# Sixteen gate tiles between the key and value tiles of a decoder step

## The chip, the cores and the metric

The kernel runs on all eight cores of one Trainium2 chip, as one launch. Each core is a NeuronCore with TensorE (matmuls, PE in the profile), VectorE (DVE), ScalarE (ACT), GpSimd (POOL) and SyncE (SP, which here only issues transfers). The metric is the device time of the slowest core in microseconds, and the time of a kernel is the median of its runs.

## What is computed

One step of a hybrid decoder layer over a prompt of 512 tokens and eight sample tokens, all in fp32. Three mixers run on the same normalised input, are weighted by sigmoid gates, and are followed by a squared-ReLU MLP:

```python
def in_projection(h, norm_g, w_in, b_gate):
    xn = rmsnorm(h, norm_g)
    parts = jnp.split(xn @ w_in, SPLIT_POINTS, axis=-1)
    gates = tuple(jax.nn.sigmoid(parts[9 + i] + b_gate[i]) for i in range(N_BRANCH))
    return parts[0:3], parts[3:6], parts[6:9], gates
...
def merge_and_mlp(h, gates, y_a, y_b, y_c, w_out, norm_mlp_g, w_up, w_down):
    mixed = gates[0] * y_a + gates[1] * y_b + gates[2] * y_c
    h = h + mixed @ w_out
    hn = rmsnorm(h, norm_mlp_g)
    return h + jnp.square(jax.nn.relu(hn @ w_up)) @ w_down
```

Mixer A is a gated depthwise convolution of width 3. Mixer B is stick-breaking attention (no softmax; each weight is a sigmoid times the product of what later keys left over). Mixer C is dilated window attention in three head groups. The sample tokens attend to 16 cached pages of 128 keys and values, which a page table names, and to cached windows, which are also shifted into the outputs.

## The kernel before

**Tokens.** Each core owns 64 prompt tokens (every eighth) and one sample token, padded to W = 66 columns. Keys and values of mixers B and C are needed for all 512 tokens, so every core computes those for the whole prompt; everything else is computed for its own 66 columns.

**Weights as tiles.** All weights come in 148 tiles of 128 x 1,024 words (0.52 MB), two to a load. The list TILES, filled by `cut`, is the order in which they are loaded and multiplied. The kinds are sk, sv (keys, values of B), dk, dv (of C; chunk 0 for the whole prompt, chunk 1 for own tokens), sq, dq (queries), cc, ch, cb (convolution), g0, g1, g2 (gates, two halves of 512 columns each, four tiles to a half), a, b, c (the mixers' output products), out, up and down. A ring of RING = 6 pairs holds them: SyncE issues pair n once tile 2n - 11 has been multiplied.

**fp32 in three passes.** A weight tile is split in two parts: ScalarE copies the rounded high part (`make_high`, four tiles ahead, five buffers), VectorE subtracts it from the tile for the low part (`make_low`, three tiles ahead), and TensorE multiplies high x high, high x low and low x high in the fast fp32r format. The last of a chunk's four tiles is mostly left whole and multiplied in plain fp32. A whole-prompt tile (sk, sv, dk, dv) keeps TensorE busy several times as long as an own-token tile.

**The order of the rest.** Everything but the projections is a stage in a hand-written list, STAGES: (t, name, n) puts stage `name` after tile t, and t + 0.5 puts it inside the whole-prompt tile t, after its first half. Each engine walks the same tiles in order, and in each first the tile's own work and then the stages that it has a part in, so a stage that waits on an engine holds all that stands behind it there. In the names of the stages, sz, pe, st and so are the stick-breaking steps per head pair (logits and softplus; weights; transpose; sum), dz, doff, dt, do and dred the same for the sample token over the gathered pages, ks the sums of the sample's own keys and values, tq, tdq, tdk, dvs the transposes of queries and keys, lx, ln, lt, lo the dilated softmax (logits, normalisation, transpose, sum), sl, sln, slt, slo the same for the sample, conv the convolution, split_* the splitting of mixer outputs. A name with a trailing underscore, or with e, is the reading part of another engine.

**PSUM.** The eight banks are four rings: M (two banks) for own-token tiles, B (four) for whole-prompt tiles, and for the small stages once these are through, R (one) for the small stages before, and Z (one) for the sample's page products. `open_bank` makes TensorE wait until the bank's last use has been read. With one bank in R each stage on it waits for the readers of the stage before. `so` has two readers' copies:

```python
def stick_out(t):
    src = await_bank(act, f"so{t}")
    for e in range(2):
        copy(osb[rows_of(e), t, 0:OWN], src[rows_of(e), HD * e:HD * e + OWN]).then_inc(taken(f"so{t}"), 1)
```

**Where the tiles stand.** Before, tiles 8 to 29 are sv, dk and dv in alternation with single dq, dk and dv tiles of own tokens; tiles 30 to 41 are the convolution's, 42 to 65 are all 24 gate tiles (g0, g1, g2 with two halves each), 66 to 75 the mixers' products, 76 on out, up and down. The dilated softmax runs beside the gate tiles. KV_END is the tile after the last dv tile.

**The other queues.** GpSimd gathers the pages into a buffer of two halves, four gathers to a chunk (0 to 3 keys, 4 to 7 values); from chunk 2 on a chunk waits until the chunk that held its half has been multiplied (`kv_used`). Between them it issues 14 window copies from DRAM to DRAM, each after a tile number. SyncE issues, among the weight pairs, the gates' bias rows (brow), token rows, attention bias, cached windows (vwin) and the results' stores; ScalarE's queue issues later, selhd, sbias and kwin at the start. A gate half is added to its bias by VectorE into a small buffer gate_in and goes from there through ScalarE's tanh.

Of the kernel before, what the change touches and what calls it, by code (L numbers as in the profile page):

```python
# [11 lines left out]
I32 = mybir.dt.int32  # L12
ALU = mybir.AluOpType
# [13 lines left out]
NG = 3  # L27
# [44 lines left out]
for _kind, _own in (("sv", [("dq", 0, COLS, k) for k in range(0, KC, 2)]),  # L72
                    ("dk", [("dq", 1, REST, 0), ("dq", 1, REST, 4), ("dk", 1, REST, 0), ("dk", 1, REST, 4)]),
                    ("dv", [("dv", 1, REST, 0), ("dv", 1, REST, 4)])):
    for _i, _k in enumerate(range(0, KC, 2)):
        cut(_kind, 0, KC, row_blocks=(_k,))
        if _i < len(_own):
            _own_kind, _chunk, _width, _own_k = _own[_i]
            cut(_own_kind, _chunk, KC, _width, (_own_k,))
for _t in range(4):  # L80
    cut("cc", _t, KC, P)
    cut("ch", _t, KC, P)
for _t in range(4):
    cut("cb", _t, KC, P)
for _b in range(3):
    for _n in range(2):
        cut(f"g{_b}", _n, KC)
# [15 lines left out]
WARM_UP = 17  # L103
SQUARES = 4
# [65 lines left out]
def on_scalar(key):  # L170
# [7 lines left out]
STAGES = [(6, "ks", 0), (7, "ks_", 0), (7, "ok", 0), (13, "ks", 1), (13, "ks_", 1), (21, "ks", 2), (21, "ks_", 2), (25, "ok", 1),  # L178
          (27, "ks", 3), (27, "ks_", 3)]
STAGES += [(STAT_STEP + 0.5, "stat", 0), (8, "tq", 0), (10.5, "dz", 0), (10, "sz", 0), (12.5, "dz", 1), (12, "sz", 1),  # L180
# [70 lines left out]
def decoder_step(nc, x, o):  # L251
    ctx = ExitStack()
    with ctx:
# [57 lines left out]
        put("ahead_of_vwin", [P, 3 * D])  # L311
        vwin = put("vwin", [P, NG, 2 * P])
# [13 lines left out]
        tg = kv_of()("tg", [W, 3, D])  # L326
# [9 lines left out]
        convv = put("convv", [P, 3 * W])  # L336
        brow = [put(f"brow{b}", [W, D]) for b in range(2)]
        put = slots_of()
        put("ahead_of_bias2", [P, 10 + 2 * KC, 2, W])
        brow.append(put("brow2", [W, D]))  # L340


# [1572 lines left out]
```

## Time and profile before

| | |
|---|---|
| median of 3 runs | 350.89 us (350.7 to 350.9) |
| the profiled execution | 350.68 us |
| its span on the slowest core (core 0) | 348.9 us; other cores 345.8 to 348.6 |
| TensorE busy | 336.5 us (96%) |
| VectorE, ScalarE, GpSimd busy | 243.7, 191.1, 46.9 us |
| DMA moved | 98.10 MB, mean 281 GB/s |

The span runs from the first to the last instruction on a core. TensorE's busy time is modelled: matmuls overlap, so one that takes 0.39 us may be followed by the next after less. A plain fp32 matmul appears as two records.

### The profile page before, as it was taken

The numbers are of one execution on the slowest core, as the hardware profiler recorded it, in microseconds if no ns is written. First come the engines' busy times: TensorE is split into PE (matmuls) and PEld (weight loads), VectorE is DVE, ScalarE is ACT, GpSimd is POOL, SyncE is SP. The second block draws the span as 40 slices with busy tenths as digits, with TensorE's granted clock in tenths as the row PEclk, the third lists the DMA queues.
The fourth block names the chain that finished last, engine by engine and source line by source line (L and its number), as shares of the span: only waits on it lengthen the run. The fifth ranks groups of instructions, "written<-read, shape, count | busy, mean of one in ns | idle before, by whom it ended". The sixth has DMA issues, their size and how long they took to land.

```text
span 348.9 us, 4958 instructions; the slowest of 8 cores (345.8 to 348.9 us)
## 1 busy us (share of the span) xinstructions
PE 336.5 (96%) x1877; PEld 239.0 (69%) x1881; DVE 243.7 (70%) x330; ACT 191.1 (55%) x292; POOL 46.9 (13%) x62
## 2 busy tenths in 40 slices
PE   7799999999999999999999999989999999999993
PEld 7677667677989888899855654444545454656992
DVE  0689793458859662576989567897778776968662
ACT  2779543455474452454169555743566647766531
POOL 3007401437310273010000000000000000000000
PEclk9899999999999999999999999999999999999999
DMA  7999896786997579779999889999999999999931
GB/s 199 338 326 319 274 278 228 187 286 174 254 282 253 181 250 300 245 217 251 325 346 319 271 302 320 343 321 326 349 342 334 349 332 348 341 333 341 302 127 31
DMA packets 18365, 98.10 MB, mean 281 GB/s; under 512 B 2955, under 2 KB 3287, under 8 KB 9237
## 3 DMA queue, kind: packets, MB, share of 16 engines
q1 hardware_dynamic: 13973, 83.38, 72.7%
q0 software_dynamic: 3776, 13.89, 13.7%
q10 hardware_dynamic: 592, 0.51, 0.5%
q8 instruction: 15, 0.25, 0.3%
q14 instruction: 9, 0.07, 0.1%
HBM read 96.82 MB, written 6.44 MB: 296 GB/s over the span
## 4 chain that ended last, share of the span: by engine, by line
PE 82%; DVE 9%; issue 3%; ACT 3%; DMA 2%; DVEq 0%; ACTq 0%
PE bankM L1371 49%; PE bankB L1371 25%; DVE rlow L1001 4%; PE bankR L1371 3%; PE bankZ L1371 3%; DMA ring<-in_w_dram 2%; ACT whi L678 1%; PE bankB L1374 1%; PE bankR L1374 1%; DVE mtmp L1004 1%; DVE lg L1004 1%; DVE mix L1001 1%; DVE convt L1001 1%; DVE lstat L1262 1%; DVE convy L1001 0%
## 5 line engine op out<-in xcount | busy, mean ns | idle before, releaser
L1001 DVE TENSOR_TENSOR rlow<-ring,whi 128x1024 fp32r<-128x1024 f32 (+1 forms) x124 | 143.9, 1181 | 41.3 <-ACT whi L678 40.4
L678 ACT ACTIVATE whi<-ring 128x1024 fp32r<-128x1024 f32 (+1 forms) x124 | 122.1, 1018 | 34.4 <-DMA ring<-in_w_dram 23.4
L1371 PE MATMUL bankM<-whi,xm 128*66 128x512 f32 (+1 forms) x132 | 42.2, 383 | 0.0
L1371 PE MATMUL bankM<-whi,hids 128*66 128x256 f32 (+1 forms) x168 | 38.9, 324 | 0.0
L1371 PE MATMUL bankM<-whi,hgs 128*66 128x512 f32 x96 | 35.4, 422 | 0.1
L1371 PE MATMUL bankB<-xsh,whi 128*128 128x512 f32 (+1 forms) x64 | 25.4, 397 | 2.9 <-DVE xsl L1004 2.9
L1371 PE MATMUL bankM<-rlow,hids 128*66 128x256 f32 (+1 forms) x84 | 26.7, 318 | 0.0
L1371 PE MATMUL bankB<-whi,xsh 128*128 128x256 f32 (+1 forms) x72 | 26.3, 365 | 0.0
L1371 PEld LDWEIGHTS bankM<-whi,hids 128*66 128x66 f32 x168 | 21.9, 136 | 5.8 <-issue 0.6
L1371 PEld LDWEIGHTS bankM<-whi,xm 128*66 128x66 f32 x132 | 17.8, 136 | 11.8 <-issue 2.9
L1371 PE MATMUL bankB<-rlow,xsh 128*128 128x256 f32 (+1 forms) x72 | 24.8, 344 | 0.0
L1371 PE MATMUL bankB<-whi,xsl 128*128 128x256 f32 (+1 forms) x72 | 24.7, 344 | 0.0
L618 POOL DMA_INDIRECT kv<-in_kpool_dram,offs x16 | 18.1, 1131 | 46.1 <-DVE offs L1087 22.1
L1371 PE MATMUL bankB<-xsh,rlow 128*128 128x512 f32 (+1 forms) x64 | 24.2, 378 | 0.0
L1371 PE MATMUL bankB<-xsl,whi 128*128 128x512 f32 (+1 forms) x64 | 24.2, 378 | 0.0
L1371 PE MATMUL bankM<-rlow,xm 128*66 128x512 f32 (+1 forms) x66 | 23.8, 361 | 0.0
L1371 PE MATMUL bankM<-xm,whi 128*128 128x396 f32 (+1 forms) x72 | 21.1, 356 | 0.0
L618 POOL DMA_INDIRECT kv<-in_vpool_dram,offs x16 | 18.4, 1148 | 18.8 <-PE bankZ L1371 14.8
L1371 PEld LDWEIGHTS bankM<-whi,hgs 128*66 128x66 f32 x96 | 13.2, 137 | 10.6 <-issue 2.6
L1371 PE MATMUL bankM<-rlow,hgs 128*66 128x512 f32 x48 | 18.9, 393 | 0.0
L1371 PE MATMUL bankM<-ring,xw 128*66 128x512 f32 (+1 forms) x44 | 18.3, 537 | 0.0
L1371 PE MATMUL bankM<-xm,rlow 128*128 128x198 f32 (+1 forms) x72 | 17.6, 250 | 0.0
(267 smaller groups left out, 546.3 us busy)
## 6 DMA issues: line engine op xcount, KB each, us to landing
ring<-in_w_dram SPq DMA_DIRECT2D x71, 1024.0 KB, 7.7
ring<-in_w_dram SPq DMA_DIRECT2D x6, 512.0 KB, 8.9
xr<-in_x_dram SPq DMA_DIRECT2D x8, 257.0 KB, 10.0
out_win_k_dram<-in_win_k_dram POOLq DMA_DIRECT2D x3, 534.0 KB, 6.6
out_win_v_dram<-in_win_v_dram POOLq DMA_DIRECT2D x3, 534.0 KB, 8.1
brow<-in_bgate_dram SPq DMA_DIRECT2D x3, 264.0 KB
bias<-in_bias_dram SPq DMA_DIRECT2D x1, 704.0 KB, 16.5
out_win_k_dram<-in_win_k_dram POOLq DMA_DIRECT2D x1, 445.0 KB, 7.6
```

What stands on the lines that cost most here:

```text
L618: nc.gpsimd.indirect_dma_start(out=kv[:, n % 2, j, :], out_offset=None, in_=x["kpool" if n < 4 else "vpool"], in_offset=bass.IndirectOffse ...
L678: return nc.scalar.activation(out, in_, ACT.Copy, **kw)
L1001: return nc.vector.tensor_tensor(out, a, b, op)
L1004: return nc.vector.scalar_tensor_tensor(out, a, scalar, b, op0, op1)
L1262: nc.vector.tensor_reduce(lstat[:, jp, 0:1], lg[:, jp, :], AX.X, ALU.max, negate=True).then_inc(l_max, 1)
L1371: return nc.tensor.matmul(out, lhsT, rhs, start=start, stop=stop, **kw)
L1374: return nc.tensor.transpose(out, in_, ident[0:rows, 0:rows])
```

## The change

The tile order in the key and value stretch becomes groups of one whole-prompt tile and two own-token tiles: dq's tiles and the sixteen tiles of g0 and g1 stand there, and the own-token tiles of dk and dv follow behind. KV_END goes from 30 to 42, the convolution from tiles 30 to 41 to tiles 46 to 57, and of the gates only g2's eight tiles (58 to 65) stay where they were. From tile 58 on the order is as before.

All stages are put to new places. The stick-breaking stages spread out over the longer stretch. doff stands directly behind so 0 in the same half-step of tile 23. The sample's value products do 0 to do 3 go to tiles 26, 28, 34 and 37. The dilated softmax (lx to slo) runs at tiles 49 to 60, beside the convolution; sl is read one stage after it is written, where it was two.

The gates' bias rows are loaded where the gates will lie (`gates`, `last_gate`), VectorE adds to them in place and ScalarE takes the tanh in place; the tanh of g0 and g1 becomes a stage at tiles 60 to 63. kwin shares the pages' memory and is loaded by SyncE behind the last gather's use, as are sbias and selhd later on. GpSimd's window copies come after other tile numbers: eight of them at tiles 31 to 41.

```diff
@@ -69,22 +69,23 @@
 REST = NG * GH * HD - COLS
-for _kind, _own in (("sv", [("dq", 0, COLS, k) for k in range(0, KC, 2)]),
-                    ("dk", [("dq", 1, REST, 0), ("dq", 1, REST, 4), ("dk", 1, REST, 0), ("dk", 1, REST, 4)]),
-                    ("dv", [("dv", 1, REST, 0), ("dv", 1, REST, 4)])):
+BESIDE = {"sv": (("dq", 0, COLS), ("g0", 0, COLS)), "dk": (("g0", 1, COLS), ("g1", 0, COLS)),
+          "dv": (("g1", 1, COLS), ("dq", 1, REST))}
+for _kind, _chunks in BESIDE.items():
+    _own = [(kind, chunk, width, k) for kind, chunk, width in _chunks for k in range(0, KC, KC * P // width)]
     for _i, _k in enumerate(range(0, KC, 2)):
         cut(_kind, 0, KC, row_blocks=(_k,))
-        if _i < len(_own):
-            _own_kind, _chunk, _width, _own_k = _own[_i]
+        for _own_kind, _chunk, _width, _own_k in _own[2 * _i:2 * _i + 2]:
             cut(_own_kind, _chunk, KC, _width, (_own_k,))
+for _kind in ("dk", "dv"):
+    cut(_kind, 1, KC, REST)
 for _t in range(4):
...
     cut("cb", _t, KC, P)
-for _b in range(3):
-    for _n in range(2):
-        cut(f"g{_b}", _n, KC)
+for _n in range(2):
+    cut("g2", _n, KC)
 for _n in range(2):
...
@@ -175,20 +177,21 @@
 STAT_STEP = 3
-STAGES = [(6, "ks", 0), (7, "ks_", 0), (7, "ok", 0), (13, "ks", 1), (13, "ks_", 1), (21, "ks", 2), (21, "ks_", 2), (25, "ok", 1),
-          (27, "ks", 3), (27, "ks_", 3)]
-STAGES += [(STAT_STEP + 0.5, "stat", 0), (8, "tq", 0), (10.5, "dz", 0), (10, "sz", 0), (12.5, "dz", 1), (12, "sz", 1),
-           (12, "pe", 0), (14.5, "dz", 2), (14, "st", 0), (14, "st_", 0), (14, "pe", 1), (14, "dz", 3), (16.5, "dz_", 0),
-           (16, "st", 1), (16, "st_", 1), (18.5, "so", 0), (18.5, "so_", 0), (18, "sz", 2), (20.5, "doff", 0),
-           (20.5, "doff_", 0), (20, "pe", 2), (22.5, "so", 1), (22.5, "so_", 1), (22, "dt", 0), (22, "dt_", 0),
-           (24.5, "sz", 3), (24, "st", 2), (24, "st_", 2), (24, "pe", 3), (24, "do", 0), (26.5, "so", 2), (26.5, "so_", 2),
-           (26, "st", 3), (26, "st_", 3), (26, "do", 1), (28.5, "so", 3), (28.5, "so_", 3), (28, "do", 2), (29, "do", 3),
-           (29, "do_", 0), (30, "dred", 0), (31, "dred_", 0)]
-STAGES += [(30, "tdq", 0), (31, "tdq_", 0), (31, "tdq", 1), (32, "tdq_", 1), (32, "tdk", 0), (33, "tdk_", 0), (34, "dvs", 0), (35, "dvs_", 0)]
-STAGES += [(41, "lx", 0), (42, "lx_", 0), (43, "lxe", 0), (43, "lx", 1), (44, "lx_", 1), (45, "ln", 0), (45, "lxe", 1), (46, "sl", 0),
-           (47, "ln", 1), (47, "lt", 0), (48, "lt_", 0), (48, "sl_", 0), (49, "sle", 0), (49, "lt", 1), (50, "lt_", 1), (50, "sln", 0),
-           (52, "slt", 0), (52, "lo", 0), (53, "slt_", 0), (53, "lo_", 0), (54, "slo", 0), (55, "slo_", 0), (56, "split_sb", 0),
-           (58, "split_dil", 0)]
+STAGES = [(6, "ks", 0), (7, "ks_", 0), (7, "ok", 0), (18, "ks", 1), (18, "ks_", 1), (30, "ks", 2), (30, "ks_", 2), (32, "ok", 1),
+          (41, "ks", 3), (41, "ks_", 3)]
+STAGES += [(STAT_STEP + 0.5, "stat", 0), (8, "tq", 0), (11.5, "dz", 0), (11, "sz", 0), (14.5, "dz", 1), (14, "sz", 1),
+           (14, "pe", 0), (17.5, "dz", 2), (17, "st", 0), (17, "st_", 0), (17, "pe", 1), (17, "dz", 3), (20.5, "dz_", 0),
+           (20, "st", 1), (20, "st_", 1), (23.5, "so", 0), (23.5, "so_", 0), (23.5, "doff", 0), (23.5, "doff_", 0),
+           (23, "sz", 2), (25, "dt", 0), (25, "dt_", 0), (26, "pe", 2), (26, "do", 0), (29.5, "so", 1), (29.5, "so_", 1),
+           (28, "do", 1), (32.5, "sz", 3), (32, "st", 2), (32, "st_", 2), (32, "pe", 3), (34, "do", 2), (35.5, "so", 2), (35.5, "so_", 2),
+           (35, "st", 3), (35, "st_", 3), (38.5, "so", 3), (38.5, "so_", 3), (37, "do", 3),
+           (37, "do_", 0), (39, "dred", 0), (40, "dred_", 0)]
+STAGES += [(42, "tdq", 0), (43, "tdq_", 0), (43, "tdq", 1), (44, "tdq_", 1), (45, "tdk", 0), (46, "tdk_", 0), (47, "dvs", 0), (48, "dvs_", 0)]
+STAGES += [(49, "lx", 0), (50, "lx_", 0), (51, "lxe", 0), (50, "lx", 1), (51, "lx_", 1), (52, "ln", 0), (52, "lxe", 1), (53, "sl", 0),
+           (53, "ln", 1), (53, "lt", 0), (54, "lt_", 0), (54, "sl_", 0), (55, "sle", 0), (55, "lt", 1), (56, "lt_", 1), (56, "sln", 0),
+           (57, "slt", 0), (57, "lo", 0), (58, "slt_", 0), (58, "lo_", 0), (59, "slo", 0), (60, "slo_", 0), (61, "split_sb", 0),
+           (62, "split_dil", 0)]
+STAGES += [(60 + _n, "gate", _n) for _n in range(4)]
 STAGES += [(LAST["ch", 3] + 1, "conv", 0), (LAST["cb", 1] + 2, "split_conv", 0)]
...
@@ -292,12 +295,8 @@
         later = place("later", [P, P])
-        selhd = place("selhd", [GH, 2, P])
         maskb = place("maskb", [P, S], BF16)
-        sbias = place("sbias", [GH, NG * (P + 1)])
-        kwin = place("kwin", [P, NG, 2, P])
-        pages = place("pages", [P, PAGES], I32)
-        pagef = place("pagef", [P, PAGES])
+        gates = place("gates", [W, 2, D])
         offs = place("offs", [P, PAGES], I32)
...
@@ -531,6 +528,9 @@
+        def gate_columns(b, cols):
+            return gates[:, b, cols] if b < 2 else last_gate[:, cols]
+
         def rows_of(e):
...
@@ -566,18 +566,25 @@
                     sp.dma_start(mask[:], x["mask"]).then_inc(mask_in, 16)
-                if n == KV_END // 2 + RING + 1:
-                    sp.wait_ge(tile_done, KV_END)
+                if n == GATE_BIAS_AT:
                     for b in range(2):
-                        sp.dma_start(brow[b][:], x["bgate"][b]).then_inc(brow_in[b], 16)
+                        sp.dma_start(gates[:, b, :], x["bgate"][b]).then_inc(gate_bias_in[b], 16)
+                if n == KV_END // 2 + 4:
                     sp.wait_ge(kv_used, 8)
...
                     sp.dma_start(bias[:].rearrange("p a b -> p (a b)"), x["bias"]).then_inc(bias_in, 16)
+                    sp.dma_start(kwin[:], x["kwin"]).then_inc(kwin_in, 16)
                     sp.dma_start(vwin[:], x["vwin"]).then_inc(vwin_in, 16)
+                if n == KV_END // 2 + RING:
+                    sp.wait_ge(tile_done, KV_END)
+                    sp.dma_start(sbias[:], x["sbias"]).then_inc(sbias_in, 16)
+                    sp.dma_start(selhd[:], x["selhd"]).then_inc(selhd_in, 16)
+                    await_bank(sp, "sz3")
+                    sp.wait_ge(own_k_made, 1)
+                    sp.dma_start(last_gate[:], x["bgate"][2]).then_inc(gate_bias_in[2], 16)
                 if n == FIRST["out", 0] // 2 + RING:
...
                     await_taken(sp, "lo")
-                    sp.wait_ge(gate_made, 6)
                     sp.dma_start(gfin[:], x["gfin"]).then_inc(gfin_in, 16)
...
@@ -594,10 +601,6 @@
                     sp.dma_start(o["conv_old"], x["conv_old"]).then_inc(conv_out, 16)
-                if n == LAST["ch", 3] // 2 + RING + 6:
-                    sp.wait_ge(bins_lo, 1)
-                    sp.wait_ge(conv_out, 32)
-                    sp.dma_start(brow[2][:], x["bgate"][2]).then_inc(brow_in[2], 16)
             for n in (1, 0):
...
@@ -653,15 +656,15 @@
             chunk(2)
-            copy_pieces(11)
+            copy_pieces(12)
             chunk(3)
             chunk(4)
-            copy_pieces(15)
+            copy_pieces(18)
             chunk(5)
-            copy_pieces(17, 19, 21, 23)
+            copy_pieces(20)
             chunk(6)
             chunk(7)
-            copy_pieces(26, 28, 30, 32, 34)
+            copy_pieces(31, 33, 35, 37, 38, 39, 40, 41)
             for n in range(2):
...
@@ -737,9 +740,7 @@
             own_samples()
-            for name, dst in (("later", later), ("selhd", selhd), ("sbias", sbias)):
-                act.dma_start(dst[:], x[name]).then_inc(small_in, 16)
-            act.dma_start(kwin[:], x["kwin"]).then_inc(kwin_in, 16)
+            act.dma_start(later[:], x["later"]).then_inc(later_in, 16)
...
@@ -892,9 +893,8 @@
                 await_taken(act, (f"g{b}", n))
-                if (b, n) == (0, 0):
-                    act.wait_ge(v_out, 16)
-                nc.scalar.activation(tg[:, b, COLS * n:COLS * n + COLS], gate_in[:, n, :], ACT.Tanh, scale=0.5).then_inc(gate_made, 1)
+                part = gate_columns(b, slice(COLS * n, COLS * n + COLS))
+                nc.scalar.activation(part, part, ACT.Tanh, scale=0.5).then_inc(gate_made, 1)
                 if (b, n) == (2, 1):
...
@@ -974,8 +974,8 @@
                     conv_low(kind, n)
-                elif gated[0:1] == "g":
-                    gate(int(gated[1]), gate_chunk)
+                elif gated == "g2":
+                    gate(2, gate_chunk)
                 for stage, n in PLAN_HALF[u] + PLAN[u]:
...
@@ -1153,16 +1153,14 @@
                     b = int(kind[1])
-                    dve.wait_ge(brow_in[b], 16)
-                    if b:
-                        dve.wait_ge(gate_made, 2 * b + n - 1)
-                    stt(gate_in[:, n, :], await_chunk(dve, chunk)[0:W, :], rs[0:W, RC + 5:RC + 6], brow[b][:, COLS * n:COLS * n + COLS],
-                        ALU.mult, ALU.add).then_inc(taken(chunk), 1)
+                    dve.wait_ge(gate_bias_in[b], 16)
+                    part = gate_columns(b, slice(COLS * n, COLS * n + COLS))
+                    stt(part, await_chunk(dve, chunk)[0:W, :], rs[0:W, RC + 5:RC + 6], part, ALU.mult, ALU.add).then_inc(taken(chunk), 1)
                 elif kind in ("c", "a", "b"):
...
                     src = await_chunk(dve, chunk)[0:W, :]
-                    gate = tg[:, "abc".index(kind), cols]
+                    gate = gate_columns("abc".index(kind), cols)
                     dst = mix[:, cols] if kind == "c" else mtmp[:]
...
```

## Rows read from the trace of the kernel before

**Rows 1.** The page's first line: span and spread over the cores.
```profile
span 348.9 us, 4958 instructions; the slowest of 8 cores (345.8 to 348.9 us)
```

**Rows 2.** Busy time by stretch on core 0: stretch and length, engines, clock, DMA.
```profile
20.00:140.00 120.00, 120.00 (x767) 94.21 (x769) 81.60 (x111) 61.57 (x103) 42.58 (x43) 1.00 0.82 256
...
160.00:200.00 40.00, 39.26 (x235) 27.51 (x233) 33.01 (x56) 22.38 (x36) 0.00 (x0) 1.00 0.98 307
```

**Rows 3.** The waits of TensorE on core 0: total, times, longest.
```profile
PE bankM L1371 <- DVE mtmp L1004: 1.1, 1, 1.1
...
PE bankM L1371 <- DVE mixs L1004: 0.7, 1, 0.7
PE bankB L1374 <- DVE lg L1267: 0.4, 1, 0.4
PE bankB L1374 <- DVE slog L1004: 0.3, 1, 0.3
```

**Rows 4.** The waits of TensorE on core 4.
```profile
core 4 of [0, 1, 2, 3, 4, 5, 6, 7], span 348.6 us
...
PE bankB L1374 <- DVE lg L1267: 1.0, 1, 1.0
...
PE bankM L1371 <- DVE rlow L1001: 0.8, 1, 0.8
```

**Rows 5.** TensorE in order of time, core 0, at lt 0 and lt 1.
```profile
182.65 0.40 PE L1371 MATMUL bankM<-rlow,xm 128*66 128x512 f32 x1
182.89 0.39 PE L1371 MATMUL bankM<-whi,xm 128*66 128x512 f32 x1
183.70 0.88 PE L1374 MATMUL bankB<-ident,lg 128*128 128x128 f32 x6 [0.42 <-DVE lg L1267]
...
187.52 0.60 PE L1374 MATMUL bankB<-ident,lg 128*128 128x128 f32 x4
...
188.63 0.48 PE L1371 MATMUL bankM<-whi,xm 128*66 128x512 f32 x1
```

**Rows 6.** Around so 0 on core 0: TensorE, then ScalarE's reader.
```profile
92.92 1.07 PE L1371 MATMUL bankR<-pT,v 128*128 128x128 f32 x8
93.75 0.48 PE L1371 MATMUL bankB<-xsh,whi 128*128 128x512 f32 x1
...
94.03 0.46 ACT L678 ACTIVATE osb<-bankR 64x64 f32<-64x64 f32 x2 [1.90 <-PE bankR L1371]
```

**Rows 7.** Stretches between TensorE starts: a cc/ch tile, cb, lx, sl, lt.
```profile
158.00:160.43 2.43, 2.43 (x19) 2.43 (x17) 1.12 (x4) 1.07 (x2) 0.00 (x0) 1.00 0.96 228
166.48:168.27 1.79, 1.79 (x19) 1.79 (x18) 1.65 (x5) 1.06 (x1) 0.00 (x0) 1.00 1.07 258
170.08:171.36 1.28, 1.28 (x8) 0.80 (x8) 1.21 (x4) 0.00 (x0) 0.00 (x0) 1.00 1.08 422
179.98:181.66 1.68, 1.68 (x25) 1.37 (x24) 1.61 (x3) 0.19 (x1) 0.00 (x0) 1.00 1.03 366
183.70:184.33 0.63, 0.63 (x6) 0.63 (x7) 0.63 (x2) 0.61 (x2) 0.00 (x0) 1.00 1.09 312
```

**Rows 8.** Stretches between VectorE starts: ch, convolution, cb, logits, normalisation, sample's logits.
```profile
163.69:165.76 2.07, 2.07 (x21) 2.07 (x20) 1.97 (x4) 1.62 (x2) 0.00 (x0) 1.00 1.00 249
165.76:168.59 2.83, 2.83 (x27) 2.83 (x27) 2.59 (x9) 1.34 (x2) 0.00 (x0) 1.00 1.05 263
168.59:170.92 2.33, 2.33 (x17) 1.93 (x17) 2.23 (x7) 0.00 (x0) 0.00 (x0) 1.00 1.00 371
174.38:176.29 1.91, 1.91 (x10) 1.13 (x9) 1.84 (x4) 1.06 (x1) 0.00 (x0) 1.00 1.03 375
182.87:183.56 0.69, 0.41 (x2) 0.00 (x0) 0.65 (x3) 0.69 (x1) 0.00 (x0) 1.00 0.87 322
187.84:188.89 1.05, 0.73 (x6) 0.46 (x5) 1.02 (x3) 0.57 (x1) 0.00 (x0) 1.00 1.09 330
```

**Rows 9.** ScalarE in order of time, core 0, at its longest wait for weights.
```profile
175.00 1.06 ACT L678 ACTIVATE whi<-ring 128x1024 fp32r<-128x1024 f32 x1 [7.17 <-DMA ring<-in_w_dram]
```

More of the change, by code:

```diff
@@ L103 @@
 WARM_UP = 17
+GATE_BIAS_AT = 8
 SQUARES = 4
@@ L310, in decoder_step @@
         put = pages_of()
-        put("ahead_of_vwin", [P, 3 * D])
-        vwin = put("vwin", [P, NG, 2 * P])
+        put("ahead_of_kwin", [P, D + 2 * LW])
+        kwin, vwin = put("kwin", [P, NG, 2, P]), put("vwin", [P, NG, 2 * P])
         slots_of = region(2 * KC * S)
@@ L325, in decoder_step @@
         kT, v, k1T, v1 = (put(n, [P, a, b]) for n, a, b in (("kT", 4, S), ("v", 4, S), ("k1T", 2, S), ("v1", 4, 2 * P)))
-        tg = kv_of()("tg", [W, 3, D])
+        last_gate = kv_of()("last_gate", [W, D])
         put = slots_of()
@@ L336, in decoder_step @@
         convv = put("convv", [P, 3 * W])
[L337 to L340, printed above, removed]
+        sbias, selhd = put("sbias", [GH, NG * (P + 1)]), put("selhd", [GH, 2, P])
         stick_of = region(4608)
@@ L350, in decoder_step @@
         slog = put("slog", [GH, NG * (P + 1)])
-        gate_in = put("gate_in", [W, 2, COLS])
         put = stick_of()
@@ L375, in decoder_step @@
         xvar, xscr = put("xvar", [P, NRS - RC]), put("xscr", [P, NRS - RC])
+        pages, pagef = put("pages", [P, PAGES], I32), put("pagef", [P, PAGES])
         put = lg_of()
@@ L413, in decoder_step @@
         x_in = [sem(f"x_in{i}") for i in range(KC)]
-        cvec_in, mask_in, pages_in, small_in, bias_in = (sem(n) for n in ("cvec_in", "mask_in", "pages_in", "small_in", "bias_in"))
+        cvec_in, mask_in, pages_in, later_in, bias_in = (sem(n) for n in ("cvec_in", "mask_in", "pages_in", "later_in", "bias_in"))
         w_last = [sem(f"w_last{i}") for i in range(HALVED)]
@@ L426, in decoder_step @@
         rs_made, gate_made, xtok_in, gfin_in = (sem(n) for n in ("rs_made", "gate_made", "xtok_in", "gfin_in"))
-        brow_in = [sem(f"brow_in{b}") for b in range(3)]
+        gate_bias_in = [sem(f"gate_bias_in{b}") for b in range(3)]
+        sbias_in, selhd_in = sem("sbias_in"), sem("selhd_in")
         xroot_made = sem("xroot_made")
@@ L950, in _ @@
                           lt_=dilated_turned, lo_=dilated_out, slt_=sample_dilated_turned, split_sb=split_sb, split_dil=split_dil,
-                          split_conv=split_conv, tm_=mix_high, th_=h_high, tu_=hidden_high,
+                          split_conv=split_conv, gate=lambda i: gate(i // 2, i % 2), tm_=mix_high, th_=h_high, tu_=hidden_high,
                           hsq=lambda n: sum_squares(("out", n), hstat, hsq_made),
@@ L1269, in sample_logits @@
             def sample_logits(_):
-                dve.wait_ge(small_in, 48)
+                dve.wait_ge(sbias_in, 16)
                 stt(slog[:], await_bank(dve, "sl")[0:GH, 0:NG * (P + 1)], SCALE, sbias[:], ALU.mult,
@@ L1623, in sample_offset @@
                 pe.wait_ge(dtot_made, 1)
-                pe.wait_ge(small_in, 48)
+                pe.wait_ge(later_in, 16)
                 mm(open_bank(pe, "doff")[:, 0:1], later[:], dtot[:], True, True).then_inc(full("doff"), 1)
@@ L1707, in sample_dilated_sum @@
                 pe.wait_ge(vwin_in, 16)
+                pe.wait_ge(selhd_in, 16)
                 out = open_bank(pe, "slo")
```

## Prediction

> **What bounds the kernel now.** The page's first line gives the span and the spread over the cores [rows 1]: core 0 ends last, at 348.9 us, in an execution that took 350.68 us; the other 1.8 us lie around the span. The median of the runs is 350.89 us, 0.21 above it. Next come busy times by stretch [rows 2]. While the key and value tiles run, TensorE is busy for all of 120.00 us. In the 40 us that hold the convolution and the first gates it lacks 0.74 us, although VectorE is busy for 33.01 of them and the DMA share is 0.98. "Busy" is a modelled end, so the steps from one matmul's start to the next must confirm it. An undisturbed 512-column step is 0.24 us (182.65 to 182.89 in [rows 5]), and the steps keep near that value even where VectorE is nearly full. So TensorE sets the time nearly everywhere, and its work is not changed: the same 148 tiles, matmuls and shapes. Only TensorE's waits can be won or lost. Core 0 has four in its middle [rows 3]: 0.4 (a transpose waits for normalised logits), 0.3 (a transpose's bank waits until VectorE has read the sample's logits), 1.1 and 0.7 (branch and output tiles wait for VectorE). Core 4 has 1.0 for the first, and 0.8 for a weight half [rows 4].
>
> **What is removed.** The first two waits stand at lt 0 and lt 1, between gate tiles. By steps [rows 5]: 182.89 to 183.70 is 0.81 where 0.24 is usual, so 0.57; 187.52 to 188.63 is 1.11, where the same six transposes take 0.63 undisturbed [rows 7], so 0.48. Together 1.05 us. After the change these stages stand in the convolution stretch, sl is read one stage after it is written, and no bias or gate row is loaded in front of the weights there; I count both waits as gone. On core 4 it is 1.0 + 0.8 + 0.48 and two drains (core 0's step lost 0.57 where its wait counts 0.42, so 0.15 each), some 2.6. The 1.1 and 0.7 stay: tiles 58 to 77, their three-tile lead on VectorE and the place of the last tanh and table load do not change.
>
> **What is added: bank R.** Bank R is single. The plan now has so 0 and doff in one half-step of tile 23, and doff opens the bank that ScalarE's two osb copies must first empty. The trace has so 0 at 92.92 and the next matmul at 93.75; ScalarE reads from 94.03 for 0.46 us, to 94.49 [rows 6]. A doff behind it could begin about 94.5, 0.75 us after TensorE was free. Low end 0.5 (its weight load passes in the wait), high 0.9 (ScalarE wakes late). Nothing is no bound: the copies cannot start before so 0 ends. Behind the wait stands half of a key tile, which nothing else can replace. Everything else on bank R has at least a small tile between write and next use.
>
> The Trainium skill (Perfetto Trace Analysis, section Optimizing Tensor Performance) says that independent matmul groups should rotate through different PSUM banks, so that one's evacuation overlaps the next's matmuls. Here so 0 and doff do not rotate, and the rows agree: by the rule the copies are on TensorE's path, without it the sum would be 0.75 lower.
>
> **What is added: VectorE between tiles 49 and 57.** The dilated softmax now shares VectorE with the convolution. Take the stretch from the end of tile 49 to slt, which waits for sln. TensorE's side [rows 7]: four cc/ch tiles at 2.43, four cb tiles at 1.79, two lx at 1.28, sl 1.68, two lt at 0.63, sum 22.4 us. VectorE's side, in program order [rows 8]: three ch products each with a 768-column subtraction, 3 x 2.07 = 6.2; two cc products (one instruction where ch has three: by estimate 2.07 less 0.8) with theirs, 2.5; two logit steps at 1.91, 3.8; two normalisations at 0.69, 1.4; the sample's logits 1.05; the convolution 2.83; the first cb product with a 1,024-column subtraction 2.33, a further subtraction 1.15; sln, by estimate 0.8 (four small instructions against the two in 0.69). Sum 22.1. VectorE starts some 0.45 late, because ScalarE first copies each bank's low part (an estimate from ScalarE's 1.07 busy in the 2.43 row, of which 0.84 is a weight half, and the wake), and twice waits again for such a copy, 0.35 together. So sln ends at 22.9 against 22.4: 0.5, with the drain 0.65. Low end 0 (no second waits), high 1.8 (all five copies waited for at 0.35, 1.4 + 0.4). I take 0.65, as both sums are of undisturbed steps. Behind slt on TensorE stand lo and tile 58, and everything after them is later by as much.
>
> **What is added or moved at no price.** *Gate tiles:* 16 of them fill the key and value stretch. Each key tile is 24 steps of 0.23 or so; a VectorE subtraction of 1.2 and ScalarE's 1.06 [rows 9] beside each gate tile fit in the 81.60 and 61.57 of 120 us [rows 2]. Without that cover each gate tile would cost 1.2. *Tanh:* four move to ScalarE at tiles 60 to 63, written in place; ScalarE is four tiles ahead and 22.38 of 40 us busy. Were it late, VectorE's subtractions, then the branch tiles, would be next. *Sample value products:* do 0 to 3 move forward against the other stages, to tiles 26, 28, 34 and 37; the gathers for do 2 and do 3 then have over 15 us each, and their wait on POOL holds only window copies. *Window copies:* eight now come at tiles 31 to 41, 0.26 to 0.53 MB each, beside SP's loads. *SP's queue:* two gate rows (0.53 MB) behind pair 8; xtok, bias, kwin and vwin (1.7 MB) behind pair 25, at tile 40, when kv_used is already 8, so pair 26 is not held; sbias, selhd and the last row behind pair 27. *ScalarE's queue* loses three loads. *DMA:* 256 GB/s for 120 us is 30.7 MB [rows 2]; 16 tiles of 0.52 MB make it 39 MB over some 143 us (four tiles of a gate half are 18 steps of 0.24 and a whole tile of about 1.7, so 23 us for sixteen): 275 GB/s, under the 307 at share 0.98 [rows 2]. The 7.17 us that ScalarE waited for weights at 175.00 [rows 9] should go, and only core 4 paid for it.
>
> **The sum.** 350.68 - 1.05 + 0.75 + 0.65 = 351.03 in the profiled execution, +0.35; on the median 350.89 + 0.35, about 351.2 us. Its own range, from 350.3 (0.5 and 0 added) to 352.5 (0.9 and 1.8).
>
> **Rivals.**
> 1. *The gates' stretch was the bound, and freeing it also ends the waits of 1.1 and 0.7* (faster). With drains that is 2.1 more: 349.1 us. For it: VectorE is at 83% in that stretch. Against it: both come in the branch stage, where VectorE is only three tiles ahead whatever came before. It decides if VectorE enters tile 66 more than a subtraction earlier. The Trainium skill (Perfetto Trace Analysis, section Optimization Strategy) says that interleaving stretches with different most-contended engines may help; by that rule this rival would be the likeliest. TensorE's 120.00 of 120 and 39.26 of 40 speak against it.
> 2. *A core with core 4's waits sets the end* (faster). It loses 2.6 and gains 1.4: 350.89 - 1.2 = 349.7. It ends only 0.3 before core 0 [rows 4]; but in this execution core 0 is last, with less to win.
> 3. *VectorE falls further behind in the convolution* (slower): at the high end 1.8 instead of 0.65, or lt 1 waits as well: 352.5. It decides once ScalarE's copies come later than 0.35 us each.
> 4. *Bias or weights land late* (slower): the 1.7 MB, pair 25 and the copies, some 4.5 MB, take 15 us at 307 GB/s, and lx 0's reader needs bias some 25 us after issue. If DMA gave half of that, VectorE would wait some 5 us and TensorE about half of it: 353.4.
> 5. *Nothing changes on TensorE's path*: its old waits stay and doff's copies are hidden: 350.9. Against it, [rows 6].
>
> **How the numbers follow.** A measurement of this kernel tells about 0.2% from no change: under 350.2 is faster, over 351.6 slower. Likeliest case 0.50 (0.02 of it faster, 0.08 slower), rival 1 0.10, rival 2 0.13, rival 3 0.15, rival 4 0.07, rival 5 0.05. Faster 0.25, slower 0.08 + 0.15 + 0.07 = 0.30, same 0.45. The range runs from rival 2 to just past rival 3, 349.7 to 352.7; rival 1 and rival 4 lie outside.
>
> **What would show it.** In the changed kernel's waits TensorE has none for lg or slog's read at lt; a new one on bank R, ScalarE's osb, of 0.5 to 0.9; one at slt on VectorE of 0 to 1.8; 1.1 and 0.7 unchanged. In stretches TensorE is busy throughout the gate tiles among the keys, and ScalarE has no wait of 7 us for a ring buffer. It is wrong if the 1.1 and 0.7 shrink, if a page gather or a weight load holds TensorE, or if the steps among mixed tiles are longer than 0.24.

## The result and the profile after

The changed kernel takes 358.87 us (median of four runs) against 350.89. The ratio is 1.0184, 95% interval 1.0152 to 1.0217, so it is slower by 1.8%. The prediction was 351.2, with a range to 352.7. The execution profiled took 357.25 us. Its page begins:

```profile
span 355.4 us, 4962 instructions; the slowest of 8 cores (351.9 to 355.4 us)
```

All eight cores grew by 3.3 to 9.4 us over [rows 1, 4] and their like. One of the four runs (391.34 us, left out of the ratio) and, in three of the four groups of runs below, every kernel, the one before included, had a lower granted clock over much of the run; there a kernel is set against the kernel before on the same chip, and the waits decide.

TensorE's waits on core 0 (total, times, longest), against [rows 3]:

```profile
core 0 of [0, 1, 2, 3, 4, 5, 6, 7], span 353.5 us
...
PE bankM L1369 <- DVE convu L1001: 4.4, 1, 4.4
...
PE bankM L1369 <- DVE mtmp L1004: 1.1, 1, 1.1
...
PE bankM L1369 <- DVE mixs L1004: 0.7, 1, 0.7
PE bankR L1369 <- ACT osb L681: 0.6, 1, 0.6
PE bankB L1372 <- DVE sself L1278: 0.6, 1, 0.6
```

The two waits for lg and slog are gone; bank R and slt have the two waits that were forecast (slt's is 1.4 on core 4); 1.1 and 0.7 are as they were. The first line is new and was not forecast: 2.5 us on cores 4 and 5, 3.8 to 4.4 on the other six. Core 7, the slowest, shows where it comes from. TensorE in order of time (start, length, instruction, idle time before it and its releaser):

```profile
177.30 0.33 PE L1369 MATMUL bankB<-own_kT,qz 128*128 128x64 f32 x2
181.71 0.48 PE L1369 MATMUL bankM<-xm,whi 128*128 128x396 f32 x1 [4.08 <-DVE convu L1001]
```

This is the start of tile 50 (cc 2), whose bank is cc 1's. It waits until VectorE has added cc 1's two parts, VectorE waits for ScalarE's copy of the low part, and ScalarE (next two fences: VectorE, then ScalarE, same core) stands on weights:

```profile
181.21 0.36 DVE L1001 TENSOR_TENSOR convu<-convu,bankM 128x198 f32<-128x198 f32 x1 [7.14 <-ACT convu L681]
```

```profile
180.04 0.84 ACT L681 ACTIVATE whi<-ring 128x768 fp32r<-128x768 f32 x1 [8.26 <-DMA ring<-in_w_dram]
180.78 0.32 ACT L681 ACTIVATE convu<-bankM 128x198 f32<-128x198 f32 x1
```

The copy that everybody needs takes 0.32 us. Ahead of it in ScalarE's stream stands the weight half of tile 52, which TensorE needs two tiles on, and it waits 8.26 us for pair 26 (6.7 to 8.6 us on the eight cores). SP had issued that pair 21 us before, at 158.88 (SP's queue, then GpSimd's, same core):

```profile
152.68 0.67 SPq L574 DMA_DIRECT2D xtok<-in_xtok_dram  x1
153.39 0.71 SPq L575 DMA_DIRECT2D bias<-in_bias_dram  x1
154.14 0.75 SPq L576 DMA_DIRECT2D kwin<-in_kwin_dram  x1
154.94 0.58 SPq L577 DMA_DIRECT2D vwin<-in_vwin_dram  x1
158.88 4.41 SPq L549 DMA_DIRECT2D ring<-in_w_dram  x2
```

```profile
151.16 0.52 POOL L652 DMA_DIRECT2D out_win_v_dram<-in_win_v_dram  x1 [5.80 <-PE bankB L1369]
152.58 0.54 POOL L652 DMA_DIRECT2D out_win_k_dram<-in_win_k_dram  x1 [0.90 <-PE bankM L1369]
154.98 0.53 POOL L652 DMA_DIRECT2D out_win_v_dram<-in_win_v_dram  x1 [1.86 <-PE bankM L1369]
```

Three window copies (1.4 MB) and SP's 1.7 MB are issued within 5 us. Of the five copies before them, which took 4 to 12 us each to land, the last was still under way. Pair 26 lands 21.1 us after its issue, bias 20.0. Stretches of core 7 (busy time of TensorE, its weight loads, VectorE, ScalarE, GpSimd; granted clock, DMA share, GB/s):

```profile
150.00:160.00 10.00, 10.00 (x77) 9.74 (x76) 5.39 (x7) 2.36 (x6) 1.59 (x3) 1.00 0.98 215
160.00:170.00 10.00, 10.00 (x77) 9.38 (x76) 6.16 (x9) 7.86 (x17) 0.00 (x0) 1.00 0.95 222
170.00:180.00 10.00, 7.64 (x49) 7.02 (x48) 2.52 (x5) 0.60 (x3) 0.00 (x0) 1.00 0.99 303
180.00:185.00 5.00, 3.29 (x13) 3.31 (x14) 3.66 (x7) 2.88 (x5) 0.00 (x0) 0.69 0.96 271
200.00:205.00 5.00, 4.76 (x44) 4.62 (x42) 4.79 (x11) 2.13 (x5) 0.00 (x0) 1.00 0.57 211
205.00:210.00 5.00, 4.67 (x24) 4.19 (x25) 2.46 (x7) 0.18 (x1) 0.00 (x0) 0.66 0.55 213
```

The DMA engines are full at 215 to 222 GB/s, where [rows 2] had 307 at the same share, in a stretch in which no copy was issued. Why full engines move fewer bytes beside copies, no run here tells.

A late pair alone is not new. In the kernel before ScalarE waits 7.17 us for weights [rows 9], 6.7 to 9.3 on the eight cores, and of the eight TensorEs only core 4's stood for a weight half after it (0.8, [rows 4]). Behind that wait in ScalarE's stream stood no copy out of a bank of the M ring; now the convolution's copy does.

And the clock column shows a second loss: behind the idle time the granted clock falls from its upper level (2.4 GHz) towards the lower (1.2), and again behind slt. From 181.71 to lx 1 at 185.80 tile 50 takes 4.09 us where a cc tile has 2.43 [rows 7].

The predicted steps are there too: doff behind so 0, with so 0's reader in between (TensorE, core 7), and lt without a wait (TensorE, core 0, against [rows 5]):

```profile
99.07 1.07 PE L1369 MATMUL bankR<-pT,v 128*128 128x128 f32 x8
100.78 0.35 PE L1369 MATMUL bankR<-dtot,later 128*128 128x1 f32 x2 [0.64 <-ACT osb L681]
```

```profile
196.01 0.87 PE L1372 MATMUL bankB<-ident,lg 128*128 128x128 f32 x6
200.24 0.82 PE L1372 MATMUL bankB<-ident,lg 128*128 128x128 f32 x6
205.16 0.34 PE L1372 MATMUL bankB<-ident,slog 4*128 4x4 f32 x3 [0.58 <-DVE sself L1278]
```

### The profile page after: what moved, and what is told of

Its sections match the earlier page's. It is cut to its first block, busy times and chain, and to the rows that moved or that the text cites. A ratio compares the mean times of both kernels' runs of the same rounds, so it can differ in the third digit from the quotient of the medians.

```text
span 355.4 us, 4962 instructions; the slowest of 8 cores (351.9 to 355.4 us)
## 1 busy us (share of the span) xinstructions
PE 338.0 (95%) x1881; PEld 240.9 (68%) x1881; DVE 244.3 (69%) x330; ACT 190.6 (54%) x292; POOL 46.9 (13%) x62
## 4 chain that ended last, share of the span: by engine, by line
PE 72%; DVE 11%; DMA 10%; issue 3%; ACT 2%; POOL 1%; DVEq 0%; ACTq 0%
PE bankM L1369 42%; PE bankB L1369 23%; DMA ring<-in_w_dram 6%; DVE rlow L1001 5%; PE bankR L1369 3%; PE bankZ L1369 2%; DMA kv<-in_kpool_dram,offs 2%; DMA cvec<-in_cvec_dram 2%; POOL kv L621 1%; ACT whi L681 1%; DVE mtmp L1004 1%; PE bankB L1372 1%; DVE convu L1001 1%; DVE mix L1001 1%; PE bankR L1372 1%
## 5 line engine op out<-in xcount | busy, mean ns | idle before, releaser
L1001 DVE TENSOR_TENSOR rlow<-ring,whi 128x1024 fp32r<-128x1024 f32 (+2 forms) x124 | 144.1, 1182 | 53.1 <-ACT whi L681 52.0
L681 ACT ACTIVATE whi<-ring 128x1024 fp32r<-128x1024 f32 (+2 forms) x124 | 121.3, 1019 | 31.4 <-DMA ring<-in_w_dram 22.5
L1369 PE MATMUL bankM<-whi,xm 128*66 128x512 f32 (+1 forms) x132 | 40.9, 374 | 0.0
L1369 PE MATMUL bankM<-xm,whi 128*128 128x396 f32 (+1 forms) x72 | 22.4, 372 | 4.1 <-DVE convu L1001 4.1
L621 POOL DMA_INDIRECT kv<-in_kpool_dram,offs x16 | 19.4, 1215 | 49.1 <-PE bankZ L1369 23.2
L621 POOL DMA_INDIRECT kv<-in_vpool_dram,offs x16 | 17.1, 1067 | 28.7 <-PE bankZ L1369 24.9
```

The lines of the kernel that those rows point to most:

```text
L621: nc.gpsimd.indirect_dma_start(out=kv[:, n % 2, j, :], out_offset=None, in_=x["kpool" if n < 4 else "vpool"], in_offset=bass.IndirectOffse ...
L681: return nc.scalar.activation(out, in_, ACT.Copy, **kw)
L1001: return nc.vector.tensor_tensor(out, a, b, op)
L1369: return nc.tensor.matmul(out, lhsT, rhs, start=start, stop=stop, **kw)
```

## The experiments

**Theory T:** the eight window copies at tiles 31 to 41 share the DMA engines with SP's 1.7 MB and pair 26; the pair is late, ScalarE stands on it in order, TensorE idles and then runs at a lower clock. **Rivals:** R1, SP's queue order alone, 1.7 MB in front of pair 26; R2, VectorE has too much between softmax and convolution; R3, the loss is what the prediction had named, only larger.

**1. Without the eight copies** (e1). Parts of four window outputs (keys and values of the two longer windows) stay unwritten, and SP's last wait counts six copies.
```diff
-            copy_pieces(31, 33, 35, 37, 38, 39, 40, 41)
```


> Leaves the last eight of the fourteen window copies out, so those parts of six window outputs are not written. Theory T (the copies at tiles 31 to 41 and SP's 1.7 MB share the DMA engines, pair 26 lands 21 us after its issue, ScalarE stands on it ahead of the convolution's copy): pair 26 lands within 15 us, ScalarE's 8.3 us wait at tile 50 falls below 3, TensorE's 4.1 us wait on VectorE's read of cc 1 falls below 0.5, its clock stays full there; 358.9 - 4.1 - 1.6 = about 353. Rival R1 (SP's queue order alone: 1.7 MB stand in front of pair 26): at most 1 us is won, 357.5 or more. Rival R2 (VectorE has too much to do between softmax and convolution): the wait stays above 3, 358.

362.85 us (median of 5), the kernel before on that chip 363.5 (of 13). That is 0.998 of it, better than the forecast (353 would be 1.006). The wait at tile 50 is gone on all eight cores, and so is ScalarE's for the pair; bias lands 7.1 us after issue on core 7 (7.1 to 10.1 on the eight cores, where it was 19.3 to 21.6). Core 7:

```profile
140.00:150.00 10.00, 10.00 (x64) 7.20 (x63) 6.31 (x8) 4.10 (x7) 0.00 (x0) 1.00 0.59 210
150.00:160.00 10.00, 10.00 (x78) 9.74 (x77) 5.39 (x7) 2.35 (x6) 0.00 (x0) 1.00 0.68 231
160.00:170.00 10.00, 10.00 (x77) 9.38 (x75) 6.08 (x9) 7.83 (x18) 0.00 (x0) 1.00 0.97 298
```

The same loads of SP now run at 298 GB/s with a share of 0.97, where with the copies it was 222 with 0.95. R1 and R2 fall as the whole cause: neither SP's order nor VectorE's work was touched.

**2. Most of the 1.7 MB behind pair 27** (e2, and e12 on another chip, beside the changed kernel).
```diff
                 if n == KV_END // 2 + 4:
-                    sp.dma_start(xtok...); sp.dma_start(kwin...); sp.dma_start(vwin...)
...
                 if n == KV_END // 2 + RING:
+                    sp.dma_start(kwin...); sp.dma_start(vwin...); sp.dma_start(xtok...)
```


> SP issues kwin, vwin and xtok (1.05 MB of the 1.7) behind pair 27 and only bias ahead of pair 26. T: pair 26 lands some 1.05 MB / 0.22 MB per us = 4.8 us sooner, about half of ScalarE's wait goes, TensorE's 4.1 falls to 0 to 1.5: about 353 to 355. R1: the wait goes altogether, about 353. R2: 358.

> SP issues kwin, vwin and xtok behind pair 27, again, on the chip of this group. T: ScalarE's wait of 8.3 us for pair 26 is about halved, TensorE's at tile 50 below 1.5, and since the copies still slow the loads, pairs 27 and 28 come late in its place, so that slt's wait is 1 to 2.4: 1.005 to 1.012 of before. R1 (SP's queue order alone): no wait for weights is left, 1.000 to 1.003.

e2: 1.0093 (1.0062 to 1.0125) of the kernel before, as T had it. e12: 376.06 us where before has 375.13 and the changed kernel 378.6. By this median alone (1.0025) e12 would be R1's; cores 0 to 3, whose clock was higher, have 362.0 against 357.0 (medians of the slowest of them), and the waits speak against R1. TensorE's waits on core 0 of e12:

```profile
PE bankB L1372 <- DVE sself L1278: 3.6, 1, 3.6
...
PE bankR L1369 <- ACT osb L681: 0.6, 1, 0.6
PE bankM L1369 <- DVE convu L1001: 0.4, 1, 0.4
```

ScalarE's wait for pair 26 falls to 4.55 us there, and the next pairs are late instead (2.50 and 2.97): the stall moves to slt, 2.1 to 3.6 on cores 0 to 3 of e12 and 1.2 to 2.4 on all eight cores of e2. The order in SP's queue decides which reader stands. R1, which forecast that no wait for weights would be left, falls.

**3. ScalarE's convolution copy ahead of its weight half** (e4, and e13 on another chip).
```diff
+                if kind in ("cc", "ch"):
+                    conv_low(kind, n)
                 if kind != "sv" and u and ...:
                     make_high(u + AHEAD_HIGH - 1)
...
-                elif kind in ("cc", "ch"):
-                    conv_low(kind, n)
```


> At each cc and ch tile ScalarE does the convolution's copy ahead of the next tile's weight half; loads and copies as in the changed kernel. T: pair 26 still lands 20 us after issue, but only ScalarE's weight half stands on it, which TensorE needs four tiles (9.7 us) later: TensorE's wait at tile 50 falls below 0.5, a wait for weights of up to 1.5 may show at tile 52: about 353 to 354.5. If the order is not the link, and TensorE lacks the weights themselves, it waits 3 or more at tile 52 instead: 357. R2: the wait stays on VectorE, 357 to 358.

> ScalarE does the convolution's copy ahead of the next weight half, again, on the chip of this group. T: TensorE's one wait of about 4 us becomes several of 0.3 to 1.5, behind VectorE, which now stands on the same pair with its subtraction; about 2 us together, and slt's is larger, 1 to 1.6: 1.008 to 1.016 of before. If ScalarE's order were the whole of it: 1.003 or less.

e4: 1.0196 (1.0096 to 1.0295); e13: 379.03 us beside 378.6 of the changed kernel (1.010 of before, as forecast), so nothing is won. On core 0 of e13 TensorE waits 1.3 and 0.5 on the convolution's banks and 1.6 at slt. VectorE, same core:

```profile
182.38 0.96 DVE L1001 TENSOR_TENSOR rlow<-ring,whi 128x768 fp32r<-128x768 f32 x1 [5.01 <-ACT whi L681]
```

VectorE's own subtraction for tile 52 stands on the same pair, ahead of its next convolution product. ScalarE's order is a link of the chain, as the trace had it, and not worth undoing by itself: e4's forecast of 353 to 354.5 was wrong.

**4. Copies between the page gathers again** (e3).
```diff
-            copy_pieces(20)
+            copy_pieces(20, 21, 23, 25)
...
-            copy_pieces(31, 33, 35, 37, 38, 39, 40, 41)
+            copy_pieces(29, 31, 33, 35, 36)
```


> All fourteen copies are made, but three of the eight late ones come between two page gathers (tiles 21, 23, 25) and the other five at tiles 29 to 36. T: as without the copies if they are done when SP's loads begin: wait at tile 50 below 1, about 353. R1: no change, 358. R2: 358. If copies between gathers cost something themselves, TensorE shows a new wait for the sample's value products at tiles 26 to 37.

1.0141 (1.0047 to 1.0235). On core 0 these copies now take 19 to 29 us to land, and the last of them are still under way when SP's loads begin: the wait at tile 50 is 0.8 on core 0, 3.8 on core 4, and on four cores the sample's value products wait 0.8 to 1.8 for a page. The forecast of 353 missed: tiles 20 to 40 did not take these eight copies without loss when they were issued earlier either.

**5. The changed kernel again, and doff and slt alone** (c1, c2, e5).
```diff
-           ... (23.5, "so", 0), (23.5, "so_", 0), (23.5, "doff", 0), (23.5, "doff_", 0),
+           ... (22, "doff", 0), (22, "doff_", 0), (23.5, "so", 0), (23.5, "so_", 0),
...
-           (57, "slt", 0), (57, "lo", 0), (58, "slt_", 0), (58, "lo_", 0), (59, "slo", 0), (60, "slo_", 0), ...
+           (58, "slt", 0), (57, "lo", 0), (59, "slt_", 0), (58, "lo_", 0), (60, "slo", 0), (61, "slo_", 0), ...
```


> The changed kernel as it is, again, on the chip of the other runs of this group, so that they can be compared with it. All theories: 1.015 to 1.022 of the kernel before, with TensorE's wait of about 4 us for VectorE's read of cc 1, or less where the granted clock is lower.

> Only the two costs that the prediction had put into its sum are taken away: doff's matmul one and a half tiles ahead of so 0 (stage 22), slt one tile later (58) with what follows it. The waits on bank R (0.6) and for the sample's softmax (0.6 to 1.4) go, 1.2 to 2 us with drains, up to 1.5 more where the clock fell behind slt; the wait of 4 us at tile 50 stays. Theory T (the late loads are the loss): still slower than before by 1.0% or more. Rival R3 (the loss is what the prediction had named, only larger): within 0.3% of before.

c1 378.44 us, e5 375.0, before 374.59; on cores 0 to 3, where the clock was higher, the slowest core has 365.1, 365.0 and 358.3 (medians). In e5 bank R's and slt's waits are gone and tile 50's stays (core 0):

```profile
PE bankM L1369 <- DVE convu L1001: 4.3, 1, 4.3
```

By the median R3 comes true (1.001) and T's forecast of 1.0% or more does not; by the waits (2.0 to 5.6 us at tile 50 on the eight cores) and by cores 0 to 3 the large loss is untouched. Why cores 0 to 3 won nothing from the two waits that went stays open; their wait at tile 50 was 4.3 to 5.6 us where c1 has 3.5 to 4.4. c2 repeats c1: 378.6 against 375.13, with 2.3 to 4.5 us at tile 50. With 1.010 and 1.009 both fall short of the forecast 1.015 to 1.022; on cores 0 to 3 the changed kernel has 1.019 and 1.021.

**6. All copies, but none while SP loads** (e6 and e11), **with slt** (e8), **with doff** (e9), **with both** (e7 and e10), the edits being those of experiment 5 and
```diff
-            copy_pieces(31, 33, 35, 37, 38, 39, 40, 41)
+            copy_pieces(29, 30, 32, 34, 51, 52, 53, 54)
```


> All fourteen copies are made; of the eight late ones, four (1.5 MB) come at tiles 29 to 34 and four (2.0 MB) at tiles 51 to 54, none at tiles 35 to 50. T: pair 26 lands within 16 us, bias too; the wait at tile 50 is below 0.5; bank R's 0.6 and slt's 0.6 stay; 0.997 to 1.003 of before. R1 (SP's queue order alone): no change against the changed kernel, 1.015 or more.

> The copies as in the run with copies around the loads, and doff and slt moved as in the run with those alone. T: no wait of TensorE is left between tile 10 and tile 66 but those of the start; against before 1.05 us less, 0.994 to 0.999 of its time. R1 and R3: 1.01 or more.

> Copies around the loads and slt one tile later; doff stays behind so 0. Theory C (the wait of 0.6 at slt is followed by a fall of the granted clock that costs several times the wait, the one of 0.6 on bank R is not): bank R's wait stays, the clock is 1.00 from 95 to 110 us and from 195 to 215, 1.05 - 0.75 = 0.3 less than before, 0.997 to 1.001 of it. Rival D (each wait costs itself and a drain): the same 0.999 here.

> Copies around the loads and doff earlier; slt stays where the change put it. C: slt's wait of 0.6 stays, the clock falls to 0.5 to 0.7 for up to 10 us behind it, 3 to 5 us: 1.006 to 1.014 of before. D: 0.65 of 1.05 us is given back: 0.999 of before.

> Copies around the loads, doff and slt moved, again, on the chip of this group. C and D: no wait left in the middle, 1.05 us less than before with the clock full: 0.994 to 0.998.

> Copies around the loads alone, again, on the chip of this group. C: 1.05 us less, 0.75 for bank R, 0.75 for slt and 3 to 5 for the clock behind it: 1.010 to 1.016 of before. D: +0.45 us, 1.001.

e6 372.69 and e7 370.82 us, beside 374.59 of before and 378.44 of c1 on the same chip; the wait at tile 50 is gone on all eight cores of both, and both are a little faster than forecast (0.995 and 0.990 of before). The other four ran on a chip with the full clock. In the table the first two rows are from the first chip, and each ratio is against the kernel before on its own chip. The table splits each span at two instructions of TensorE: its first matmul on the slots kept whole (xw, in tile 7) and its first on bins (tile 66). The first part differs with the start (42.5 to 46.8 us, whatever the kernel), the last is 131.3 to 131.7 in all, so the middle is what the edits change.

| kernel | ratio (95%) | middle, us, least and most of 8 cores |
|---|---|---|
| before | 1 | 171.1 to 172.9 |
| changed | 1.0184 (1.0152, 1.0217) | 177.1 to 180.2 |
| e11: copies around the loads | 0.9994 (0.9962, 1.0025) | 171.2 to 175.9 |
| e9: with doff earlier | 1.0041 (1.0015, 1.0067) | 170.4 to 175.0 |
| e8: with slt later | 0.9949 (0.9931, 0.9966) | 170.6 to 170.7 |
| e10: with both | 0.9904 (0.9887, 0.9921) | 169.7 to 169.8 |

Moving eight copies gives the whole loss back (e11): pair 26 and bias are in time again, and between 150 and 215 us TensorE, VectorE and ScalarE show no wait for a load on any core. The same 10 us as in experiment 1, core 7 of e11:

```profile
160.00:170.00 10.00, 10.00 (x77) 9.38 (x75) 6.20 (x9) 7.70 (x17) 0.00 (x0) 1.00 1.00 316
```

e10 beats both kernels: 349.03 us where before has 352.2 on that chip. It and e8 gain 2.1 and 1.6 us more than the 1.05 and 0.3 that were forecast. What is left on e10's core 3, with the start's waits left out:

```profile
PE bankM L1369 <- DVE mtmp L1004: 1.0, 1, 1.0
...
PE bankM L1369 <- DVE mixs L1004: 0.7, 1, 0.7
```

e9 and e11 tell C from D, the two theories of e8's forecast. Both keep slt's wait of 0.6 on all eight cores, but not all pay alike. Core 3, then core 4 of e11:

```profile
95.00:105.00 10.00, 9.36 (x51) 7.00 (x50) 5.64 (x7) 3.85 (x8) 0.00 (x0) 1.00 1.02 265
...
195.00:200.00 5.00, 4.42 (x41) 4.28 (x38) 4.82 (x11) 1.86 (x4) 0.00 (x0) 0.92 0.94 220
200.00:205.00 5.00, 5.00 (x22) 4.53 (x22) 1.82 (x5) 0.18 (x1) 0.00 (x0) 0.50 1.04 281
205.00:210.00 5.00, 5.00 (x16) 3.00 (x16) 1.83 (x3) 3.45 (x6) 0.00 (x0) 0.55 0.65 252
```

```profile
195.00:200.00 5.00, 4.42 (x36) 4.00 (x36) 4.29 (x11) 0.18 (x1) 0.00 (x0) 1.00 0.98 225
200.00:205.00 5.00, 5.00 (x32) 3.67 (x31) 2.22 (x3) 3.83 (x6) 0.00 (x0) 1.00 0.97 301
205.00:210.00 5.00, 5.00 (x22) 2.78 (x23) 3.68 (x11) 4.52 (x9) 0.00 (x0) 1.00 0.88 296
```

Core 3's middle is 175.7 us, core 4's 171.3: the fall costs 4.4. It came on four of eight cores in e9 and on four in e11 (1.5 to 4.7 us each), and in no core of e8 and e10, which have no wait there. Bank R's wait of the same 0.6 lowered the clock on no core of the changed kernel, e8 and e11 (95 to 105, above). So C's fall of the clock is there, but only on some cores, and e11's twelve runs lie in two groups of six, 349.9 to 351.3 and 353.7 to 355.5 us. As numbers C's forecasts were too high, since they had every run pay: 1.010 to 1.016 for e11, whose 0.9994 is nearer D's 1.001, and 1.006 to 1.014 for e9, whose 1.0041 lies between C and D (0.999). The traces decide for C, not the times.

**7. The kernel before, traced again** (b1).

> The kernel before, as it is, for its trace on the chip of this group. Its ratio to itself is 1.000, within 0.3%. If the version with copies around the loads, doff and slt moved gains more than the 1.05 us of the sum because other cores than core 0 lost more, cores 4 to 7 show waits of 2 to 3 us or a clock below 1.00 between 160 and 225 us; if not, no core loses more than 1.5.

373.61 us beside 375.13 for the same kernel in its group; there cores 0 to 3 have a middle of 171.9 to 172.6. No wait of 2 us or more shows in the middle; cores 4 to 7 had a lower clock (middle 175.0 to 176.7), so b1 can't tell for them. As far as the traces show, e10's gain is not one large wait of another core: on the first chip the middle of before is up to 172.9 (core 4, which had 1.0 and 0.8 in [rows 4]), in e10 169.8 everywhere, and the slowest of eight sets the time. On core 0 it is 171.1 to 169.8, 1.3 where the sum said 1.05; the other 0.3 were not found. How much of e10's 3.2 us is the start's scatter on its chip stays open.

## Why the prediction was wrong

**What bounds.** Right as to the work: the last part (131.4 to 131.7 us before, 131.3 to 131.6 after) did not change. "Only TensorE's waits" left out that its clock can fall behind a wait.

**Removed, 1.05.** The waits went as forecast; by the middle of e10 it is 1.3 to 1.4 on five cores and up to 3.1 on core 4, where the forecast was 2.6.

**Bank R, 0.75 (0.5 to 0.9).** Right in mechanism and size: e8 against e10, 170.65 to 169.8, 0.85.

**VectorE at slt, 0.65 (0 to 1.8).** Right as far as it went: 170.4 to 169.8 is 0.6 on the cores of e9 whose clock held. It left out what the granted clock does behind that wait: 1.5 to 4.7 us more on half the cores of e9 and e11. In the changed kernel five cores pay there (core 7: 0.66 from 205 to 210).

**The step that failed** stands under "added or moved at no price": *DMA* ("275 GB/s, under the 307 at share 0.98") and *Window copies* ("beside SP's loads"). The average came true:

```profile
20.00:165.00 145.00, 144.36 (x877) 106.69 (x876) 100.78 (x130) 75.50 (x125) 43.42 (x46) 1.00 0.93 267
```

(core 0 of the changed kernel; 267 GB/s where 275 was forecast). But the average was not the peak, and 307 was read in a stretch without copies; with them the engines gave 215 to 222. So pair 26, whose issue was rightly said to be "not held", landed 21 us after it. ScalarE's wait of 7.17 us, which "should go", became one of 6.7 to 8.6 on every core, with the convolution's copy behind it; that wait was one of the prediction's own signs of being wrong. Two sizes in that step are slightly off and decide nothing: by its own steps the sixteen tiles add up to 24.1 us, not 23, and the eight copies have 0.22 to 0.55 MB, not 0.26 to 0.53. On core 0 the middle shows the size: 178.4 less the 171.2 that the same kernel has with its copies elsewhere is 7.2 us, 4.4 of it the wait, the rest the drain and the clock behind it (0.50 from 180 to 185). The Trainium skill (DMA: Bandwidth & Descriptors, section Issuing engines are not separate DMA queues) says that DMAs started by the scalar, sync or gpsimd engine run on the same 16 DMA engines and interleave; e1 agrees, where leaving out GpSimd's copies brought SP's bias from 20.0 us to 7.1 on core 7.

**Rivals.** Rival 4 ("bias or weights land late") was the right family with 0.07 of the chances. But bias, after 20 us, was still in time for a reader some 25 us behind its issue; what held was pair 26, by way of ScalarE's in-order stream, and 353.4 was 5.5 us short. The Trainium skill (PSUM — Partial Sum Buffer, section Engine vs sequencer instructions) calls the queues of ScalarE and VectorE strict FIFO; the 0.32 us copy behind 8.26 us of waiting agrees, and e13, where the stall went on to VectorE's stream. Rival 1 fell: the 1.1 and 0.7 are in every kernel on a full clock. Rivals 2 and 5 fell: core 4 lost its old waits and grew by 3.3 us all the same, and doff's wait is there. Rival 3 fell: slt's wait stayed at 0.6 on seven cores. Without the late copies the sum of waits comes near: e11's cores whose clock held have 171.2 to 171.3, core 0 of before 171.1, and +0.35 was forecast.

## What to carry to other kernels

Add up the DMA of the crowded 20 us, not of the whole stage, and take the rate from a stretch with the same kinds of transfers; a copy on another queue is not free because its queue is idle. For each load that may come late, read down the in-order streams of its readers: the first small instruction behind it may be the one that TensorE needs. Before pricing a wait of half a microsecond at its own length, look what the clock does behind it.

## What the runs showed of the hardware

Copies from DRAM to DRAM beside loads: 215 to 222 GB/s at a DMA share of 0.95 to 0.98 with them, 298 at 0.97 without (core 7 of the changed kernel and of e1). The moved copies of e11 lower the rate again (220 and 225 GB/s from 195 to 200, cores 3 and 4), but there none of the three engines waits for a load. The same wait of 0.6 us had two outcomes: inside a key tile of 512- and 128-column products (bank R) the granted clock stayed 1.00; at slt, behind convolution tiles of 132 and 66 columns and ahead of 4-column transposes, it fell on four cores of eight in e9 and in e11 (to 0.50 on five of these eight) and stayed 1.00 on the other four, with the same instructions. Which of these differences decides was not tested.
